# Spread of the weights with rings of two and 80 row jobs, and a passage to the experts with two more tiles loaded ahead

**Profile.** How to read it: one execution, slowest core, us unless ns; L and a number is a source line. 1 busy time by engine, 2 the same in 40 slices (tenths; PEclk the granted TensorE clock), 3 DMA queues, 4 the chain that set the end, 5 groups by cost and what they waited for, 6 DMA issues and landing times.

```text
span 3125.7 us, 48327 instructions
## 1 busy us (share of the span) xinstructions
PE 2975.7 (95%) x17450; PEld 1671.2 (53%) x17450; DVE 2313.1 (74%) x4671; ACT 993.3 (32%) x1420; POOL 1271.3 (41%) x875
## 2 busy tenths in 40 slices
PE   7989998899995999999679999999999999999999
PEld 4445464455553777777445555555555554444444
DVE  3355475369997666666388888888888888999996
ACT  4322364234432555555222222222222222222221
POOL 1013011034333121222266666666655655555562
PEclk9999899999997999999889999999999999999999
DMA  3110101212211455555598888888888878888884
GB/s 99 55 54 14 55 1 34 68 60 75 75 36 68 163 201 190 178 186 195 202 319 275 282 272 273 291 285 274 274 273 284 292 258 285 299 305 297 307 290 170
DMA packets 256176, 594.95 MB, mean 190 GB/s; under 512 B 20768, under 2 KB 127408, under 8 KB 252976
## 3 DMA queue, kind: packets, MB, share of 16 engines
q1 hardware_dynamic: 180016, 318.63, 30.3%
q0 software_dynamic: 73728, 268.47, 24.3%
q10 hardware_dynamic: 2304, 6.29, 0.6%
HBM read 513.63 MB, written 79.69 MB: 190 GB/s over the span
## 4 chain that ended last, share of the span: by engine, by line
PE 43%; DMA 3%; DVE 2%; issue 1%; SPq 1%; ACT 0%; POOL 0%; DVEq 0%; ACTq 0%
PE f_y L238 9%; PE f_y L240 9%; PE f_y L239 9%; PE f_hid L238 5%; PE f_hid L239 5%; PE f_hid L240 5%; DMA f_v_in<-in_peer_v 2%; PE f_u_ps L2181 2%; SPq L2147 1%; DMA f_g_in<-dense_weights 1%; DMA f_rows<-in_peer_u,p_row_index 1%; DVE f_rows L2320 1%; DVE p_h L2330 1%; DVE p_h L2312 0%; DVE f_a_lo L2362 0%
## 5 line engine op out<-in xcount | busy, mean ns | idle before, releaser
L238 PE MATMUL f_y<-f_v_hi,f_a_hi 128*128 128x512 f16 x1536 | 583.1, 380 | 12.8 <-DVE p_h L2312 12.7
L239 PE MATMUL f_y<-f_v_lo,f_a_hi 128*128 128x512 f16 x1536 | 582.9, 379 | 0.0
L240 PE MATMUL f_y<-f_v_hi,f_a_lo 128*128 128x512 f16 x1536 | 582.7, 379 | 0.0
L2279 POOL DMA_INDIRECT f_rows<-in_peer_u,p_row_index x256 | 354.2, 1383 | 210.2 <-DVE f_rows L2320 128.5
L2279 POOL DMA_INDIRECT f_rows<-in_peer_v,p_row_index x256 | 310.6, 1213 | 286.0 <-DVE p_h L2330 256.8
L2320 DVE SCALAR_TENSOR_TENSOR f_rows<-f_rows,p_xs 128x1024 f32<-128x1024 f32 x256 | 380.2, 1519 | 50.2 <-DMA f_rows<-in_peer_u,p_row_index 50.2
L2330 DVE SCALAR_TENSOR_TENSOR p_h<-f_rows,f_row_a,p_h 128x1024 f32<-128x1024 f32 x256 | 397.9, 1554 | 20.8 <-DMA f_rows<-in_peer_v,p_row_index 13.9
L2312 DVE SCALAR_TENSOR_TENSOR p_h<-f_y,p_h 128x512 f32<-128x512 f32 x384 | 263.2, 685 | 105.6 <-PE f_y L240 103.3
L2290 POOL TENSOR_TENSOR f_v_lo<-f_v_in,f_v_hi 128x1024 f16<-128x1024 f32 x128 | 281.3, 2197 | 143.9 <-ACT f_v_hi L2254 142.6
L238 PE MATMUL f_hid<-p_act_hi,x_u_hi 128*128 128x384 f16 x1008 | 330.4, 328 | 2.0 <-DVEq L2297 2.0
L239 PE MATMUL f_hid<-p_act_lo,x_u_hi 128*128 128x384 f16 x1008 | 330.4, 328 | 0.0
(11 more groups left out here) (314 smaller groups left out, 5343.0 us busy)
## 6 DMA issues: line engine op xcount, KB each, us to landing
f_v_in<-in_peer_v SPq DMA_DIRECT2D x128, 512.0 KB
dense_weights<-e_stage SPq DMA_DIRECT2D x24, 2048.0 KB, 8.6
f_g_in<-dense_weights SPq DMA_DIRECT2D x32, 1536.0 KB
x_u_in<-in_peer_u SPq DMA_DIRECT2D x64, 512.0 KB
e_u_in<-in_peer_u SPq DMA_DIRECT2D x48, 512.0 KB
x_gel<-early_tiles SPq DMA_DIRECT2D x64, 384.0 KB
early_tiles<-e_gel SPq DMA_DIRECT2D x48, 384.0 KB, 2.5
a_w_in<-in_w_in SPq DMA_DIRECT2D x24, 512.0 KB, 3.7
```

The lines of the kernel that those rows point to most:

```text
L238: pe.matmul(out, a_hi, b_hi, start=first, stop=False)
L239: pe.matmul(out, a_hi, b_lo, start=False, stop=False)
L240: return pe.matmul(out, a_lo, b_hi, start=False, stop=last)
L2279: nc.gpsimd.indirect_dma_start(out=rows[q % ROWS][:], out_offset=None, in_=table, in_offset=bass.IndirectOffsetOnAxis(ap=T.row_index[:, ti ...
```

**Old kernel.**

| | before |
|---|---|
| time, median of 3 runs | 3127.78 us (3124.86 to 3131.33) |
| the profiled execution's own time, and its span | 3127.37 us, 3125.7 us |
| TensorE busy in the span | 2975.7 us, 95% |
| VectorE busy | 2313.1 us, 74% |
| GpSimd busy | 1271.3 us, 41% |
| ScalarE busy | 993.3 us, 32% |
| moved by DMA | 594.95 MB, 190 GB/s over the span |
| granted TensorE clock, mean | 0.976 |

**Task.**

```python
def peer_mixer(x2, w_q, sub_keys, u, v):         # u, v: 16384 experts x 1024
    ...                                          # scores, top 16 of each of 8 heads: idx, weights g
    def block(args):
        xc, ic, gc = args
        h = jnp.einsum('td,ted->te', xc, jnp.take(u, ic, axis=0))
        a = jax.nn.gelu(h, approximate=False) * gc
        return jnp.einsum('te,ted->td', a, jnp.take(v, ic, axis=0))
```

**Modification.** In `spread_weights` the early tiles' buffers (`u_in`, `u_hi`, `u_lo`, `gel` and their semaphores) become rings of two in place of four, and so SyncE loads tile n+2 behind the store of tile n, where it loaded tile n+4 there. GpSimd gathers and VectorE computes the first 80 row jobs between the spread's steps, and five more gathers are left in buffers that both functions share. VectorE's and GpSimd's loops are written out. The comparison that makes `right` reads f16 copies of its operands in place of f32. The spread's end also loads the `u` of the two next tiles for `experts`. `experts` starts with these: it issues the first load of the table at once, and splits two tiles ahead of its first steps. The 304 row jobs that are left to the 64 tiles in full are spread evenly, 4 or 5 a tile; the last 64 tiles keep two each.

```diff
+EARLY_RING = 2
+ROWS = 5
+SPREAD_JOBS = 80
 def spread_weights(nc, io, T):
-        E = EarlyTiles(nc, io, T, S, EARLY_S, EARLY_R * PEER_H, EARLY_S * NBLOCK)
+        E = EarlyTiles(nc, io, T, S, EARLY_RING, EARLY_R * PEER_H, EARLY_S * NBLOCK)
+        def ring_at(blk, b):
+            return blk * (EARLY_S // EARLY_RING) + b // EARLY_RING, b % EARLY_RING
 ... vector
+            def row_job(q):
+                row = F.rows[q % ROWS][:]
+                dve.wait_ge(row_loaded[q % ROWS], 16 * (q // ROWS + 1))
+                nc.vector.scalar_tensor_tensor(row, row, 1.0, T.xs[:, 0, :], ALU.mult, ALU.mult,
+                                               accum_out=T.row_hid[:, 0, q:q + 1]).then_inc(row_used, 1)
-                    nc.vector.tensor_tensor(right[r][:], lanes(T.iota[:], 1, P, BANK_T, P),
-                                            lanes(key1_t[:, toks], 2, P, BANK_T, P), ALU.is_equal)
+                nc.vector.tensor_tensor(right[r][:], lanes(iota1[:], 1, P, BANK_T, P),
+                                        lanes(key1[:, toks], 2, P, BANK_T, P), ALU.is_equal)
+                for q in range(SPREAD_JOBS * n // ALL, SPREAD_JOBS * (n + 1) // ALL):
+                    row_job(q)
 ... gpsimd
-                for b in range(EARLY_S):
-                    E.low(pool, blk, b)
+            for n in range(BLOCKS_TILES):
+                E.low(pool, *ring_at(n // EARLY_S, n % EARLY_S))
+                upto = SPREAD_JOBS * (n + 1) // BLOCKS_TILES + ROWS if SPREAD_JOBS or n + 1 == BLOCKS_TILES else 0
+                for q in range(fetched, upto):
+                    fetch(q)
 ... sync
                 for b in range(EARLY_S):
-                    E.keep(sp, blk, b)
-                    if not last:
-                        E.load(sp, blk + 1, b)
+                    E.keep(sp, *ring_at(blk, b))
+                    if b + EARLY_RING < EARLY_S or not last:
+                        E.load(sp, *ring_at(blk, b + EARLY_RING))
 ...
+            for b in range(2):
+                rows = slice((N_EARLY + 2 + b) * P, (N_EARLY + 3 + b) * P)
+                sp.wait_ge(next_turned, b + 1)
+                sp.dma_start(F.u_in[b][:], io.peer_u[0, rows, :]).then_inc(next_loaded, 16)
 def experts(nc, io, T):
-            return min(JOBS, 6 * late + 2 * early)
+            return min(JOBS, SPREAD_JOBS + LATE_JOBS * late // EARLY_FROM + 2 * early)
 ... sync
-                    if m % GROUP == 0 and not (first and m == 0):
+                    if m % GROUP == 0:
                         load_g(m // GROUP, n)
-                    elif not (first and m < 2):
+                    elif not (first and m < 4):
                         sp.wait_ge(u_turned, BASE + n - 1)
                         sp.dma_start(u_in[m % 2][:], u_v[view, m]).then_inc(u_loaded[m % 2], 16)
-                    if first and m == 2:
-                        load_g(0, 0)
 ... scalar
+            hi_u(2, 2)
+            hi_v(0)
+            gelu(1)
+            hi_u(3, 3)
+            hi_v(1)
+            hi_a(0)
+            hi_a(1)
+            for n in range(2, NE):
 ... gpsimd
-            for q in range(ROWS):
-                fetch(q)
 ... vector
+            lo_u(2, 2)
+            lo_u(3, 3)
             for n in range(NE):
                 step(n)
```

More of the change, by code:

```diff
@@ L1890, in spread_weights @@
         right = [S.sb(f"right{r}", [P, BANK_T, P], F16) for r in range(RING)]
-        key2, w_hi, w_lo = (S.sb(n, [P, DSEQ], F16) for n in ("key2", "w_hi", "w_lo"))
+        iota1 = S.sb("iota1", [P, P], F16)
+        key1, key2, w_hi, w_lo = (S.sb(n, [P, DSEQ], F16) for n in ("key1", "key2", "w_hi", "w_lo"))
         stage = [S.sb(f"stage{b}", [P, NKEYS, TB]) for b in range(2)]
@@ L1900, in spread_weights @@
         F = T.first
+        row_loaded = [S.sem(f"row_loaded{b}") for b in range(ROWS)]
+        row_used = S.sem("row_used")
         next_loaded = S.sem("next_loaded")
@@ L1915, in _ @@
             c.step(nc.vector.tensor_copy(iota[:], lanes(T.iota[:], 2, P, P, BANK_T)))
+            c.step(nc.vector.tensor_copy(iota1[:], T.iota[:]))
+            c.step(nc.vector.tensor_copy(key1[:], key1_t))
             c.link(nc.vector.tensor_copy(key2[:], key2_t))
@@ L1918, in _ @@
             c.link(nc.vector.tensor_tensor(w_lo[:], w_t, w_hi[:], ALU.subtract))
[L1919 to L1928, removed]
-                    nc.vector.tensor_tensor(right[r][:], lanes(T.iota[:], 1, P, BANK_T, P),
-                                            lanes(key1_t[:, toks], 2, P, BANK_T, P), ALU.is_equal)
-                    dve.wait_ge(same_done, blk * STEPS + s + 1)
-                    nc.vector.tensor_tensor(left[r][:, 0], same[s % 2][:], each(w_hi), ALU.mult)
-                    nc.vector.tensor_tensor(left[r][:, 1], same[s % 2][:], each(w_lo), ALU.mult).then_inc(built, 1)
+            def row_job(q):
[3 more added lines that the diff above has]
+                                               accum_out=T.row_hid[:, 0, q:q + 1]).then_inc(row_used, 1)
@@ new lines, in _, with each @@
+            ALL = NBLOCK * STEPS
+            for n in range(ALL):
+                s, r = n % STEPS, n % RING
+                toks = slice(n * BANK_T, (n + 1) * BANK_T)
+                def each(x):
+                    return lanes(x[:, toks], 1, P, P, BANK_T)
+                nc.vector.tensor_tensor(same[s % 2][:], iota[:], each(key2), ALU.is_equal).then_inc(same_done, 1)
+                dve.wait_ge(spread, BASE - RING + 1 + n)
+                nc.vector.tensor_tensor(right[r][:], lanes(iota1[:], 1, P, BANK_T, P),
+                                        lanes(key1[:, toks], 2, P, BANK_T, P), ALU.is_equal)
+                dve.wait_ge(same_done, n + 1)
+                nc.vector.tensor_tensor(left[r][:, 0], same[s % 2][:], each(w_hi), ALU.mult)
+                nc.vector.tensor_tensor(left[r][:, 1], same[s % 2][:], each(w_lo), ALU.mult).then_inc(built, 1)
+                for q in range(SPREAD_JOBS * n // ALL, SPREAD_JOBS * (n + 1) // ALL):
+                    row_job(q)
@@ L1956, in step @@
                         if half == 0 and b + 1 < EARLY_S:
-                            E.turn(pe, blk, b + 1)
+                            E.turn(pe, *ring_at(blk, b + 1))
                         elif half == 0 and not last:
-                            E.turn(pe, blk + 1, 0)
-                        E.hidden(pe, blk, b, half)
+                            E.turn(pe, *ring_at(blk + 1, 0))
+                        E.hidden(pe, *ring_at(blk, b), half)
             E.turn(pe, 0, 0)
@@ L2002, in step @@
                         if half == 0 and b + 1 < EARLY_S:
-                            E.split(act, blk, b + 1)
+                            E.split(act, *ring_at(blk, b + 1))
                         elif half == 0 and not last:
-                            E.split(act, blk + 1, 0)
-                        E.gelu(act, blk, b, half)
+                            E.split(act, *ring_at(blk + 1, 0))
+                        E.gelu(act, *ring_at(blk, b), half)
             E.split(act, 0, 0)
@@ L2022, in _, with fetch @@
             E.prime_gpsimd(pool)
-            with pool.Fori(0, NBLOCK) as blk:
-                for b in range(EARLY_S):
-                    E.low(pool, blk, b)
+            def fetch(q):
+                if q >= ROWS:
+                    pool.wait_ge(row_used, q - ROWS + 1)
+                nc.gpsimd.indirect_dma_start(
+                    out=F.rows[q % ROWS][:], out_offset=None, in_=io.peer_u[0],
+                    in_offset=bass.IndirectOffsetOnAxis(ap=T.row_index[:, 0, q:q + 1], axis=0)).then_inc(
+                        row_loaded[q % ROWS], 16)
+            BLOCKS_TILES = EARLY_S * NBLOCK
+            fetched = 0
+            for n in range(BLOCKS_TILES):
[3 more added lines that the diff above has]
+                    fetch(q)
+                fetched = max(fetched, upto)
+            for b in range(ROWS):
+                pool.wait_ge(row_loaded[b], 16 * (SPREAD_JOBS // ROWS + 1))
         @block.sync
@@ L2038, in step @@
                                      stage[slot][:].rearrange("p i t -> p (i t)")).then_inc(stored[slot], 16)
-            for b in range(EARLY_S):
+            for b in range(EARLY_RING):
                 E.load(sp, 0, b, again=False)
@@ L2047, in _ @@
             step(NBLOCK - 1, True)
+            for b in range(2):
+                rows = slice((N_EARLY + 2 + b) * P, (N_EARLY + 3 + b) * P)
+                sp.wait_ge(next_turned, b + 1)
+                sp.dma_start(F.u_in[b][:], io.peer_u[0, rows, :]).then_inc(next_loaded, 16)
             for slot in range(2):
                 sp.wait_ge(stored[slot], BASE + 16 * NBLOCK)
+            sp.wait_ge(next_loaded, 64)
             E.all_kept(sp, EARLY_S * NBLOCK)
@@ L2058 @@
 NE = NKEYS
-ROWS = 5
 def experts(nc, io, T):
@@ L2077, in experts @@
         v_lo = [[S.sb(f"v_lo{g}{j}", [P, D], F16) for j in range(GROUP)] for g in range(2)]
-        rows = [S.sb(f"rows{b}", [P, D]) for b in range(ROWS)]
```

(43 more changed lines are left out.)

**Predicted.** The prediction took TensorE to bound the spread, with the ring of two making each turn wait for a load. It summed 3128 + 285 - 22 to about 3390 us, between 3310 and 3460.

**After the run.** New time over old: 1.1092, so slower.

The kernel with the change takes 3469.15 us (median of 4 runs, 3467.49 to 3470.8) against 3126.86 us before, in runs beside each other: the ratio is 1.1092, with a 95% interval of 1.1073 to 1.1112. It is 342 us slower.

What follows compares the result with a forecast made beforehand.

Steps and rivals of the forecast that it cites:

- the place of one load in SyncE's order: In the spread, the load of tile n+2 stands behind tile n's store, so each turn waits for a whole load.
- the size of the loss at each of 46 turns: In the spread, about 6.2 us lost for each of 46 early tiles, 285 us.
- Issue and landing of a load: At each early tile's turn in the spread, 0.55 us until the load is issued and about 4.2 us to land.
- Slower work behind each wait: In the spread, the wait brings TensorE's clock down, adding an estimated 1.5 us a tile.
- The passage from the spread to the experts: Gathered rows, loaded tiles and row jobs moved out take about a third of its bytes away: 22 us gained.
- The other side: In the spread, loads land before the turns after all, only the passage counts: about 3103 us; chance of faster 0.03.
- The row jobs and gathers fit into that slack: In the spread, VectorE is busy for 27 of 42 us and DMA for half, leaving room for them.
- The f16 comparison only widens it: In the spread, comparing f16 copies in place of f32 leaves more slack; no size given.
- The terms of the spread: In the spread, waits for loads and slower work behind them, about 6.2 us for each of 46 tiles, 285 us.

**Why the prediction had the cause and missed the size.**

The main cause of the outcome is the place of one load in SyncE's order. With rings of two the load of early tile n+2 stands behind the store of tile n, which waits for that tile's gelu, and TensorE wants to turn tile n+2 about when that gelu ends. With only the load put ahead of the store the changed kernel took 3122.9 us against 3469 us, so this order carries all of the loss; the ring and this order put alone into the kernel before took 3429 us (one run), so some 306 of the 342 us need nothing else of the change.

The prediction said this, and forecast 3390 us, in a range of 3310 to 3460; the kernel took 3469. The step that failed is the size of the loss at each of 46 turns, taken as 6.2 us (0.55 until the load is issued, 4.2 to land, 1.5 for slower work behind the wait), which gave 285 us. The spread grew by 351.7 us, 7.6 us a turn.

- Issue and landing of a load, taken as a wait of about 4.75 us a turn: loads landed in 4.9 us (median), and the waits were 254.4 us over 46, 5.5 each. The prediction went from 3.3 us, seen for a load at the passage, to 4.2 us for the store ahead of it and the gathers together. With the ring and its order alone, so with the store and no gather, a load landed in 4.1 us and a turn waited 4.5 us: the 4.2 us covered the store and left nothing for the gathers. With gathers and row jobs the waits came to 49 us more in all.
- Slower work behind each wait, an estimate of 1.5 us a turn: it was 97.3 us over 46, 2.1 us. The mechanism was right. With matmuls put into the wait, the granted clock in the spread rose from 0.84 to 0.98 and the kernel was 89 us faster, 83 of them in the spread. The Trainium skill's page "TensorE: Matmul & The Clock Gate", section "HAM oscillation — how this bites in real kernels", describes a kernel that waits for a load in each tile and starts each next tile cold; the trace agrees, with a turn of 1.97 us behind a wait of 5.4 us, against 1.04 us with no wait.
- The passage from the spread to the experts, taken as 22 us gained by the bytes that were moved out of it: 11.3 us. With the load put ahead of the store, what follows the spread took 1600.9 us with the 80 row jobs moved out and 1609.6 us with none moved, against 1614.9 us before, so the jobs gave about 9 us. The bytes were not all that counted: TensorE waited 30.1 us for one load, the `u` of the fifth tile, which SyncE issued 26 us into the stage behind four loads of `v`. With it put ahead the kernel gained 5 to 12 us, by which measure is taken, and a wait of 21.7 us for VectorE stood in its place.
- The other side, that the loads land before the turns, was priced at 3103 us (3128 less 22 is 3106). The kernel with the load ahead of the store is this case, and it took 3122.9 us: the passage gave 14 us, and the row jobs took 11 us in the spread.
- "The row jobs and gathers fit into that slack", the time in which VectorE was idle in the spread: in the kernel as changed they seemed to, since the waits of TensorE gave VectorE time. With those waits gone, VectorE was busy for 420 of 420 us, and the spread took 522.3 us with the 80 jobs and 511.5 us without. The slack was 35% by busy time. It went to the jobs, and as much again to one operation that met GpSimd's subtraction.
- "The f16 comparison only widens it": its median was 686 ns on f32 before and 693 ns on f16 after, so it gave nothing of note.

The terms of the spread were 67 us too small (351.7 less 285) and the gain at the passage 11 us too large, and that is the 79 us between forecast and time, within the spread of the runs.

**What to carry to other kernels.**

When a ring of buffers is made smaller, write down for each load which event lets the issuing queue reach it, not only which event frees its buffer: here the buffer was free 28 us before its load was issued, more than one and a half tiles of that kernel, and the waits ahead of it in the same queue took that time away. A wait of several microseconds in every tile costs TensorE more than itself, so price the clock with it. Slack that an average of busy time shows can be taken up by operations that lengthen once they meet another engine's; a row with the two running at the same time, if the trace has one, is worth more than the share.

**What the runs showed of the hardware.**

- A VectorE multiplication of two f16 tensors, 128x512, took 0.41 us alone and 2.74 us where GpSimd's subtraction of 2.13 us ran beside it, and ended 0.3 us behind that. The Trainium skill's page "SBUF — State Buffer", section "Who interferes with whom", has it that "a DVE instruction with two SBUF inputs contends with a GpSimd instruction that reads SBUF" (DVE is VectorE); the trace agrees. In the kernel before, this multiplication and the subtraction did not meet (its mean was 418 ns, its longest 420).
- The comparison that fills `right` took 0.69 us (median) on f32 operands in the kernel before and 0.69 us on f16 ones in the changed kernel, while three other f16 operations of the same size took 0.42 us. In the kernel before it met GpSimd's subtraction in ten of 48 tiles, and then took 1.33 us.
- A 512 KB load that was issued behind the store of a tile landed in 4.1 us (median, 4.6 at most) with the ring alone and no gather in the stage, and in 4.9 us (6.6 at most) in the changed kernel with 85 gathers spread over it, though DMA was busy for less than half of the time. Where it was issued a tile ahead, again with no gather, the median was 4.3 us and the longest 9.8 us.
